# Two-layer block on one core: the third projection chunk's weights asked for and split one place earlier

## The chip, the cores and the metric

One core of a Trainium2 chip runs the whole program. The metric is the device time of one execution in microseconds, the median of several runs. The core's engines are TensorE (PE), VectorE (DVE), ScalarE (ACT), GpSimd (POOL) and SyncE (SP); SP issues nearly all DMAs here and waits ahead of each, in program order.

## The reference, cut to what matters

Two transformer layers with adaptive normalization are followed by a third block. The change lies in the first layer's input projection, over 256 tokens of x and 256 of ctx:

```python
shift, scale, gate = jnp.split(jax.nn.silu(c) @ ada_w[i] + ada_b[i], 3, axis=-1)   # the same for c_ctx
h  = rms_norm(x, pre_g[i]) * (1.0 + scale) + shift      # hc from ctx with the modulation of c_ctx
p  = h @ w_in                                           # i = 0: 1024 x 4096
q, k, v, z = split(p); q, k = apply_rope(q), apply_rope(k)
y  = (diff_attention(q, k, v) * silu(z)) @ w_out
x  = x + gate * rms_norm(y, post_g[i])
```

## The kernel before

**Tiles.** All matrix products run as three products of rounded halves: a weight block is rounded to float32r (`w_hi`, on ACT, L1451), its rest is formed by a subtraction (`w_lo`, on DVE, L2033), and PE multiplies high by high, high by low and low by high. The projection `in0` has 8 chunks of 512 weight columns; a chunk has two halves of 1 MB (512 of the 1024 rows). Halves are numbered through: chunk c has the halves 2c and 2c+1. PE runs a chunk as four units t = 0 to 3 of 24 matmuls (12 with the first half, then 12 with the second). Chunk 0 holds values; chunks 1 to 4 (`BY_FEATURES`) hold queries and keys, whose output has features on partitions (PE lines L873 to L875); chunk 5 holds values again (L884 to L886); 6 and 7 run beside the attention.

**Buffers.** Weights land in `raw`, six slots of 1 MB (`RAW`). Load number n of the list that `loads_plan()` builds goes to slot n mod 6, and SP waits ahead of it until load n-6 has been emptied (`emptied`). A first half counts as emptied when the chunk's last unit has used it (`s_wused`, w_first_half_used), a second half when the last unit has ended (its bank is full), and a modulation half when PE has multiplied it (`s_adaused`, ada_first_half_used, or its bank is full). `w_hi` is a ring of three slots, filled in the order of the halves and freed in the same manner.

**Beside it.** The list also holds the second layer's modulation weights (`ada1` 1 to 3, two halves of 1 MB each), which PE multiplies in `ada_half` (L924) straight behind the last unit of chunks 1, 2 and 3 (`BESIDE_IN0`), and the gate weights `ada0g` 1, which DVE sums in `gate_block` (L2314) in chunks 4 and 5 (`SUMMED_IN0`). The first chunk of the gate weights goes to `kT`, and `ada1` 0 to `xs`, both outside of the ring. Where SP comes to those two is set by two ifs in its loop over the list.

**Order on ACT and DVE.** Each goes through the units with `run_chunk`. Behind unit 0 of chunk c both split half 2c+2 (`unit_in0`), ahead of its last unit half 2c+3 (DVE in chunks 1 and 2 behind unit 2), and at its end up to half 2c+`ahead`. For a unit of chunks 1 to 4, ACT rounds the context part (`round_context`, L1589) when the bank is full, DVE turns the x part (`rotate0`, L2278 to L2288), ACT rounds that (`round_x`, L1582) and DVE forms its rest (`rest_x`, L2267). Both engines take their instructions in program order, so that a split which waits for a landing holds everything behind it.

The load list from number 2 on, with c for a chunk of `in0`, each entry two loads: before c1, ada1 1, c2, ada1 2, c3, ada1 3, c4, ada0g 1, c5, c6, c7.

Of the kernel before, what the change touches and what calls it, by code (L numbers as in the profile page):

```python
# [77 lines left out]
def loads_plan():  # L78

    def both(stage, c):  # L80
        return [(stage, c, h) for h in range(2)]

    plan = []
    for c in range(8):
        plan += both("in0", c)
        for t in range(NT):
            for part in BESIDE_IN0.get((c, t), ()):
                if part:
                    plan += both("ada1", part)
        if c == 4:  # L90
            plan += both("ada0g", 1)
    for stage, chunks in (("out0", 2), ("in1", 5), ("out1", 2), ("in2", 6), ("out2", 2)):
        for c in range(chunks):
            plan += both(stage, c)
            if stage == "in1" and c < 2:
                plan += both("ada1", 4 + c)
    for j in range(FFN_STEPS):
        plan += [("gu", j, 0), ("gu", j, 1)]
        if j > 0:
            plan.append(("down", j - 1, 0))  # L100
    plan.append(("down", FFN_STEPS - 1, 0))
    return plan
# [198 lines left out]
def block_kernel(nc, a, out):  # L301
    loads = loads_plan()
# [6 lines left out]
    with ctx:  # L309
# [242 lines left out]
        def raw_view(n):  # L552
            return raw[:, n % RAW, 0:half_size(loads[n])].rearrange("p (k n) -> p k n", n=half_width(loads[n]))
# [11 lines left out]
        for g, (stage, c, h) in enumerate(halves):  # L565
# [6 lines left out]
            else:  # L572
                key = (stage, c, 1) if stage == "gu" else (stage, c, gemm_tiles(stage, c)[-1])
                b, n = place[key]
# [3 lines left out]
        for g, key in enumerate(halves):  # L578
# [3 lines left out]
            b, n = place[("in1", 2, NT - 1)]  # L582
# [25 lines left out]
        pows, pow_at, n = [], {}, 0  # L608
# [20 lines left out]
        @block.sync  # L629
        def _(sp):  # L630
            

            def load(dst, src, s):
                sp.dma_start(dst, src).then_inc(s, 16)

            def stream(n):

                if n >= RAW:
                    sp.wait_ge(*emptied[n - RAW])
                dst = raw_view(n)  # L640
                parts = half_src(*loads[n])
                if len(parts) == 1:
                    sp.dma_start(dst, parts[0]).then_inc(landed[n % RAW], 16)
                else:
                    for i, part in enumerate(parts):
                        sp.dma_start(dst[:, :, i * FFN_COLS:(i + 1) * FFN_COLS], part).then_inc(landed[n % RAW], 16)


            def modulation(c):
                for h in range(2):  # L650
                    n = 2 * c + h
                    for w, src in enumerate(half_src("ada0", c, h)):
                        sp.dma_start(ada0_bufs[n][:, :, w * 2 * P:(w + 1) * 2 * P], src).then_inc(ada0_landed[n], 16)  # L653

            load(silu_t[0:8, 0, :], a["c"].rearrange("a (k p) -> (a k) p", p=P), s_cin)
            load(silu_t[8:16, 0, :], a["c_ctx"].rearrange("(k p) -> k p", p=P), s_cin)
            load(ident[:], a["k_ident"], s_cin)
            first = half_src(*loads[0])[0]
            modulation(0)
            sp.dma_start(raw_view(0)[:, 0:2, :], first[:, 0:2, :]).then_inc(s_firstin, 16)  # L660
            for t in range(XT):
                load(xs[:, XT + t, :], a["ctx"][0, t * P:(t + 1) * P, :], s_ctxin)
            modulation(1)
            sp.dma_start(raw_view(0)[:, 2:4, :], first[:, 2:4, :]).then_inc(landed[0], 16)
            modulation(2)
            stream(1)
            modulation(3)
            for n in range(2, len(loads)):
                if loads[n] == ("in0", 2, 0):

                    b, at = place[("ada0", 1, 0)]
                    sp.wait_ge(full[b], at + 1)
                    for h in range(2):
                        load(gate_place[h], half_src("ada0g", 0, h)[0], s_gatein)
                if loads[n] == ("ada1", 1, 0):

                    sp.wait_ge(s_xn, xn_base["norm0"] + NT)
                    for h in range(2):
                        load(ada1_place[h], half_src("ada1", 0, h)[0], s_ada1in)
                if loads[n] == ("out0", 1, 0):  # L680

                    b, at = place[("s0", NT * HEADS - 1, 1)]
                    sp.wait_ge(full[b], at + 1)
                    for t in range(NT):
                        src = a["x"] if t < XT else a["ctx"]
                        load(xs[:, t, :], src[0, (t % XT) * P:(t % XT + 1) * P, :], s_again)
                    load(k_flat[:, 0:D], a["ada_b"][0, 2 * D:3 * D].partition_broadcast(P), s_par1)
                    load(k_flat[:, D:2 * D], a["ada_b"][1, 2 * D:3 * D].partition_broadcast(P), s_par1)
                    load(k_flat[:, 2 * D:3 * D], a["post_g"][1].partition_broadcast(P), s_par1)
                    load(k_flat[:, 3 * D:4 * D], a["post_g"][0].partition_broadcast(P), s_par1)  # L690
                if loads[n] == ("out1", 0, 0):

                    sp.wait_ge(s_res, NT)
                    load(gain2, a["norm1_w_2"][0].partition_broadcast(P), s_gain2)
                if loads[n] == ("gu", 0, 0):

                    b, at = place[("ret_s", HEADS - 1)]
                    sp.wait_ge(full[b], at + 1)
                    load(gain3, a["norm2_w_2"][0].partition_broadcast(P), s_gain3)
                if loads[n] == ("in2", 0, 0):  # L700

                    b, at = place[("pv1", XT * HEADS - 1)]
                    sp.wait_ge(full[b], at + 1)
                    load(onehot, a["k_onehot"], s_onehot)
                if loads[n] == ("in2", 3, 0):

                    b, at = place[("bias",)]
                    sp.wait_ge(free[b], at + 1)
                    sp.dma_start(toep_dram, toep).then_inc(s_toepw, 16)
                if loads[n] == ("in2", 5, 0):  # L710

                    sp.wait_ge(s_xn, xn_base["norm2"] + XT)
                    load(decay, a["k_decay"], s_par2)
                    sp.wait_ge(s_toepw, 16)
                    load(gn_wb[:, 0, :], a["ret_gn_w_2"][0].partition_broadcast(P), s_par2)
                    load(gn_wb[:, 1, :], a["ret_gn_b_2"][0].partition_broadcast(P), s_par2)
                    for t in range(XT):
                        band = bass.AP(toep_dram.tensor, t * P, [[1, P], [COLS, HEADS], [1, 256]])
                        load(biasm[:, t], band, s_toepr)
                stream(n)  # L720
            for t in range(XT):
                for c in range(2):
                    r = slice(c * COLS, (c + 1) * COLS)
                    sp.wait_ge(s_outr, 2 * t + c + 1)
                    sp.dma_start(out[0, t * P:(t + 1) * P, r], xs[:, t, r]).then_inc(s_store, 16)
            sp.wait_ge(s_store, 32 * XT)
# [79 lines left out]
        h_base, n = {}, 0  # L806
# [631 lines left out]
        def _(act):  # L1438
# [16 lines left out]
            def run_chunk(stage, c, unit, before_norm=False, ahead=4):  # L1455
                g0 = half_no[(stage, c, 0)]
                tiles = gemm_tiles(stage, c)
                for t in tiles:
                    if t == tiles[-1] and not before_norm:
                        split_through(g0 + 3)  # L1460
                    unit(c, t)
                if not before_norm:
                    split_through(g0 + ahead)
# [180 lines left out]
                    split_through(half_no[("in0", c, 0)] + 2)  # L1644

            for c in range(5):
                run_chunk("in0", c, unit_in0, ahead=3)
            act.wait_ge(s_lamin, 1)
            seq.note(act.activation(lam_s[:, 2:4], lam_s[:, 0:2], ACTF.Exp).then_inc(s_lamout, 1), s_lamout)
            run_chunk("in0", 5, last_in0, before_norm=True)  # L1650
            for p in range(NT * HEADS):
# [5 lines left out]
                n = XT * P if STEPS0[p][0] >= XT else NT * P  # L1657
# [147 lines left out]
            for p in range(XT * HEADS):  # L1805
# [5 lines left out]
                if p % 4 == 3:  # L1811
                    c, t = z_units1[p // 4]
# [210 lines left out]
        def _(dve):  # L2023
# [13 lines left out]
            def run_chunk(stage, c, unit, before_norm=False, ahead=4):  # L2037
                g0 = half_no[(stage, c, 0)]
                tiles = gemm_tiles(stage, c)
                for t in tiles:  # L2040
                    if t == tiles[-1] and not before_norm:
                        split_through(g0 + 3)
                    unit(c, t)
                if not before_norm:
                    split_through(g0 + ahead)
# [287 lines left out]
                    split_through(half_no[("in0", c, 0)] + 2)  # L2333

            for c in range(5):
                run_chunk("in0", c, unit_in0, ahead=3)
            dve.wait_ge(s_late, 16 * N_LATE)
            seq.note(dve.tensor_scalar(sel_r[:], sel[:], 1.0, None, ALU.mult).then_inc(s_v, 1), s_v)
            pairs = lamb[:].rearrange("p (a b) d -> p a b d", a=2)
# [316 lines left out]
            for p in range(XT * HEADS):  # L2656
# [11 lines left out]
                if p in GATED_BESIDE1:  # L2668
                    c, t = GATED_BESIDE1[p]
# [409 lines left out]
```

## Time and profile before

| | us |
|---|---|
| median of 3 runs (777.95 to 778.5) | 778.44 |
| the profiled execution's own time | 778.1 |
| its span, first to last instruction | 776.1 |
| PE busy / DVE busy / ACT busy | 763.7 / 553.0 / 392.1 |

The profile is that of one execution. Its span leaves out what lies ahead of the first instruction and behind the last, 2.0 us here. Busy time of PE says how long it had matmuls in flight. A place where an engine sat idle is given in brackets at the instruction behind it, with what released it.

### The profile page before, as it was taken

The numbers are of one execution on the slowest core, as the hardware profiler recorded it, in microseconds if no ns is written. First come the engines' busy times: TensorE is split into PE (matmuls) and PEld (weight loads), VectorE is DVE, ScalarE is ACT, GpSimd is POOL, SyncE is SP. The second block draws the span as 40 slices with busy tenths as digits, with TensorE's granted clock in tenths as the row PEclk, the third lists the DMA queues.
The fourth block names the chain that finished last, engine by engine and source line by source line (L and its number), as shares of the span: only waits on it lengthen the run. The fifth ranks groups of instructions, "written<-read, shape, count | busy, mean of one in ns | idle before, by whom it ended". The sixth has DMA issues, their size and how long they took to land.

```text
span 776.1 us, 11232 instructions
## 1 busy us (share of the span) xinstructions
PE 763.7 (98%) x4137; PEld 614.3 (79%) x4137; DVE 553.0 (71%) x990; ACT 392.1 (51%) x749; POOL 42.0 (5%) x55
## 2 busy tenths in 40 slices
PE   8999999999999999999999999999999999999998
PEld 6777777877777888867888888787788888888886
DVE  3546998987677867599767776998977554554553
ACT  4542123238788765556566656634544444434341
POOL 1020000000001010111100002200100000000000
PEclk9999999999999999999999999999999999999999
DMA  9997355333000085149221144952325855665511
GB/s 319 359 397 257 132 217 195 116 119 115 1 1 1 1 333 206 57 164 351 93 72 56 49 149 171 366 206 104 113 68 173 271 163 166 209 207 180 208 61 55
DMA packets 72409, 125.71 MB, mean 162 GB/s; under 512 B 2858, under 2 KB 36860, under 8 KB 71204
## 3 DMA queue, kind: packets, MB, share of 16 engines
q1 hardware_dynamic: 71520, 123.00, 46.0%
q10 hardware_dynamic: 388, 1.08, 0.4%
q0 software_dynamic: 448, 0.92, 0.3%
q8 instruction: 34, 0.56, 0.3%
q14 instruction: 19, 0.16, 0.1%
HBM read 123.92 MB, written 1.06 MB: 161 GB/s over the span
## 4 chain that ended last, share of the span: by engine, by line
PE 69%; DVE 17%; SPq 5%; DMA 3%; ACT 3%; issue 2%; POOL 0%; DVEq 0%; ACTq 0%
PE psum L884 14%; PE psum L886 13%; PE psum L885 13%; DVE w_lo L2033 5%; PE psum L1093 3%; DMA raw<-in_a_w_in 3%; PE psum L1118 3%; SPq L653 3%; PE psum L1414 3%; PE psum L1413 3%; PE psum L1412 3%; PE psum L1010 3%; PE psum L1189 2%; PE psum L873 2%; PE psum L874 2%
## 5 line engine op out<-in xcount | busy, mean ns | idle before, releaser
L885 PE MATMUL psum<-w_lo,act_hi 128*128 128x512 f32 (+1 forms) x624 | 242.1, 388 | 0.0
L884 PE MATMUL psum<-w_hi,act_hi 128*128 128x512 f32 (+1 forms) x584 | 236.3, 405 | 1.2 <-DVE w_lo L2033 0.8
L886 PE MATMUL psum<-w_hi,act_lo 128*128 128x512 f32 (+1 forms) x584 | 226.8, 388 | 0.0
L2033 DVE TENSOR_TENSOR w_lo<-raw,w_hi 128x2048 fp32r<-128x2048 f32 (+1 forms) x68 | 153.2, 2260 | 65.0 <-ACT w_hi L1451 65.0
L1451 ACT ACTIVATE w_hi<-raw 128x2048 fp32r<-128x2048 f32 (+1 forms) x72 | 136.2, 1895 | 68.1 <-PE psum L886 30.2
L884 PEld LDWEIGHTS psum<-w_hi,act_hi 128*128 128x128 f32 x584 | 109.7, 188 | 33.7 <-issue 11.4
L885 PEld LDWEIGHTS psum<-w_lo,act_hi 128*128 128x128 f32 x624 | 117.5, 188 | 20.1
L886 PEld LDWEIGHTS psum<-w_hi,act_lo 128*128 128x128 f32 x584 | 109.6, 188 | 23.2
L2002 POOL TENSOR_TENSOR rstd<-ms,half_neg 128x1 f32<-128x1 f32 (+3 forms) x38 | 35.5, 937 | 519.1 <-DVE ms L2074 519.1
L873 PE MATMUL psum<-act_hi,w_hi 128*128 128x512 f32 x128 | 50.6, 396 | 3.2 <-DVE w_lo L2033 3.2
L874 PE MATMUL psum<-act_lo,w_hi 128*128 128x512 f32 x128 | 49.9, 390 | 0.0
L875 PE MATMUL psum<-act_hi,w_lo 128*128 128x512 f32 x128 | 49.8, 389 | 0.0
L1612 ACT ACTIVATE sc<-psum,nmax 128x512 f32<-128x512 f32 (+1 forms) x64 | 36.7, 586 | 20.6 <-DVE nmax L2355 20.6
L1527 ACT ACTIVATE sc<-psum 128x512 f32<-128x512 f32 (+1 forms) x59 | 30.7, 522 | 16.5 <-PE psum L1010 9.3
L2355 DVE TENSOR_REDUCE nmax<-psum 128x2 f32<-128x1024 f32 (+1 forms) x32 | 30.4, 954 | 10.4 <-PE psum L1093 10.3
L1413 PE MATMUL psum<-w_lo,act_hi 128*128 128x512 f32 x88 | 34.2, 389 | 0.0
L1958 ACT ACTIVATE sc<-psum 128x256 f32<-128x256 f32 x22 | 8.4, 383 | 50.6 <-PE psum L886 50.6
L873 PEld LDWEIGHTS psum<-act_hi,w_hi 128*128 128x128 f32 x128 | 24.0, 188 | 11.8 <-DVE w_lo L2033 4.5
L1412 PE MATMUL psum<-w_hi,act_hi 128*128 128x512 f32 x80 | 31.2, 390 | 0.0
L1414 PE MATMUL psum<-w_hi,act_lo 128*128 128x512 f32 x80 | 31.1, 389 | 0.0
L1010 PE MATMUL psum<-ident,sc 128*128 128x128 f32 x184 | 29.6, 274 | 0.4 <-ACT sc L1913 0.4
L1118 PEld LDWEIGHTS psum<-vbuf,sc 128*128 128x128 f32 x192 | 26.1, 191 | 3.9 <-ACT sc L1527 0.9
(302 smaller groups left out, 1126.6 us busy)
## 6 DMA issues: line engine op xcount, KB each, us to landing
raw<-in_a_w_in SPq DMA_DIRECT2D x15, 1024.0 KB, 7.3
raw<-in_ada_w SPq DMA_DIRECT2D x12, 1024.0 KB, 5.2
raw<-in_w_out SPq DMA_DIRECT2D x12, 1024.0 KB, 5.7
raw<-in_w_gate SPq DMA_DIRECT2D x22, 512.0 KB, 4.1
raw<-in_w_up SPq DMA_DIRECT2D x22, 512.0 KB, 5.1
raw<-in_w_down SPq DMA_DIRECT2D x11, 1024.0 KB, 5.0
raw<-in_b_w_in SPq DMA_DIRECT2D x10, 1024.0 KB, 7.8
raw<-in_w_in SPq DMA_DIRECT2D x10, 1024.0 KB, 5.8
```

Source lines behind the costliest of these rows:

```text
L873: pe.matmul(o, hi[:, tile_cols(t)], act_hi[:, k, :], start=(k == 0), stop=False)
L874: pe.matmul(o, hi[:, tile_cols(t)], act_lo[:, k, :], start=False, stop=False)
L875: mm = pe.matmul(o, lo[:, tile_cols(t)], act_hi[:, k, :], start=False, stop=(k == KT - 1))
L884: pe.matmul(oh, x_hi, hi, start=(k == 0), stop=False)
L885: pe.matmul(o[:, 0:n], x_hi, lo, start=False, stop=False)
L886: mm = pe.matmul(oh, x_lo, hi, start=False, stop=(k == KT - 1))
L1010: mm = pe.transpose(o[:, tile_cols(i)], src[:, tile_cols(i)], ident[:])
L1412: pe.matmul(oh, x_hi, hi, start=(j == 0 and i == 0), stop=False)
L1413: pe.matmul(o, x_hi, lo, start=False, stop=False)
L1414: mm = pe.matmul(oh, x_lo, hi, start=False, stop=(last and i == 1))
L1451: ins = act.activation(hi, weights, ACTF.Copy)
L2033: ins = dve.tensor_tensor(rest, weights, hi.bitcast(F32), ALU.subtract)
```

## The change

It moves the loads of chunks 2, 3 and 4 one place forward in the list, each ahead of the modulation weights `ada1` 1, 2 and 3. The list from number 2 on is then c1, c2, ada1 1, c3, ada1 2, c4, ada1 3, ada0g 1, c5, c6, c7. The issues of the gate weights to `kT` and of `ada1` 0 to `xs` are moved behind chunk 2's two loads, the gate weights first. On ACT and DVE `ahead` is 4 in chunk 0 and 3 as before in chunks 1 to 4, so that half 4 (chunk 2's first) is rounded and its rest formed at the end of chunk 0 and no longer behind unit 0 of chunk 1.

```diff
 def loads_plan():
...
     for c in range(8):
-        plan += both("in0", c)
+        if c == 0 or c - 1 not in range(1, 4):
+            plan += both("in0", c)
+        if c in range(1, 4):
+            plan += both("in0", c + 1)
         for t in range(NT):
...
             for n in range(2, len(loads)):
-                if loads[n] == ("in0", 2, 0):
+                if loads[n] == ("ada1", 1, 0):
 
                     b, at = place[("ada0", 1, 0)]
                     sp.wait_ge(full[b], at + 1)
                     for h in range(2):
                         load(gate_place[h], half_src("ada0g", 0, h)[0], s_gatein)
-                if loads[n] == ("ada1", 1, 0):
-
                     sp.wait_ge(s_xn, xn_base["norm0"] + NT)
                     for h in range(2):
                         load(ada1_place[h], half_src("ada1", 0, h)[0], s_ada1in)
...
             for c in range(5):
-                run_chunk("in0", c, unit_in0, ahead=3)
+                run_chunk("in0", c, unit_in0, ahead=3 if c else 4)
```

The last change stands twice, once in ACT's program and once in DVE's.

SP's queue from chunk 1's loads to chunk 3's, before (`in_a_w_in` are chunks of `in0`; `in_ada_w` of 128x2048 is modulation, of 128x4x512 gate weights):

```order
L643 DMA raw<-in_a_w_in 128x4x512 x2
L634 DMA xs<-in_ada_w 128x2048 [waits xn_ready]
L634 DMA xs<-in_ada_w 128x2048
L643 DMA raw<-in_ada_w 128x2048 x2
L634 DMA kT<-in_ada_w 128x4x512 [waits bank6_full]
L634 DMA kT<-in_ada_w 128x4x512
L643 DMA raw<-in_a_w_in 128x4x512 [waits w_first_half_used]
L643 DMA raw<-in_a_w_in 128x4x512 [waits bank5_full]
```

The same place with the change:

```order
L646 DMA raw<-in_a_w_in 128x4x512 x4
L637 DMA kT<-in_ada_w 128x4x512 [waits bank6_full]
L637 DMA kT<-in_ada_w 128x4x512
L637 DMA xs<-in_ada_w 128x2048 [waits xn_ready]
L637 DMA xs<-in_ada_w 128x2048
L646 DMA raw<-in_ada_w 128x2048 [waits w_first_half_used]
L646 DMA raw<-in_ada_w 128x2048 [waits bank5_full]
```

Chunk 2's halves have come to stand right behind chunk 1's, with no wait, and the modulation weights `ada1` 1 have come behind them, with the waits for chunk 0.

Further down the same queue, before, from the loads that wait for chunk 2 to chunk 5's (`ada1` 3, c4, ada0g 1, c5):

```order
L643 DMA raw<-in_ada_w 128x2048 [waits w_first_half_used]
L643 DMA raw<-in_ada_w 128x2048 [waits bank5_full]
L643 DMA raw<-in_a_w_in 128x4x512 [waits ada_first_half_used] x2
L643 DMA raw<-in_ada_w 128x4x512 [waits w_first_half_used]
L643 DMA raw<-in_ada_w 128x4x512 [waits bank5_full]
L643 DMA raw<-in_a_w_in 128x4x512 [waits ada_first_half_used]
L643 DMA raw<-in_a_w_in 128x4x512 [waits bank6_full]
```

With the change, from the loads that wait for chunk 2 on (`ada1` 2, c4, ada1 3, ada0g 1, c5):

```order
L646 DMA raw<-in_ada_w 128x2048 [waits w_first_half_used]
L646 DMA raw<-in_ada_w 128x2048 [waits bank5_full]
L646 DMA raw<-in_a_w_in 128x4x512 [waits ada_first_half_used] x2
L646 DMA raw<-in_ada_w 128x2048 [waits w_first_half_used]
L646 DMA raw<-in_ada_w 128x2048 [waits bank5_full]
L646 DMA raw<-in_ada_w 128x4x512 [waits ada_first_half_used] x2
L646 DMA raw<-in_a_w_in 128x4x512 [waits w_first_half_used]
L646 DMA raw<-in_a_w_in 128x4x512 [waits bank5_full]
```

The slot of each pair has changed its former owner: `ada1` 2 now waits for chunk 2, `ada1` 3 for chunk 3, and chunk 5 for chunk 4, where before they waited for chunk 1, chunk 2 and `ada1` 3.

## Rows read from the trace of the kernel before

**Rows 1.** The page: engines, busy us (share of the span) and instructions.

```profile
PE 763.7 (98%) x4137; PEld 614.3 (79%) x4137; DVE 553.0 (71%) x990; ACT 392.1 (51%) x749; POOL 42.0 (5%) x55
```

**Rows 2.** Timeline of PE: start us, us, instructions, [idle before <-releaser].

```profile
55.30 0.50 PE L873 MATMUL psum<-act_hi,w_hi 128*128 128x512 f32 x1 [0.81 <-DVE w_lo L2033]
...
76.31 1.90 PE L924 MATMUL psum<-raw,cstat 128*32 128x512 f32 x16
...
82.69 0.50 PE L873 MATMUL psum<-act_hi,w_hi 128*128 128x512 f32 x1 [1.54 <-DVE w_lo L2033]
...
101.96 1.92 PE L924 MATMUL psum<-raw,cstat 128*32 128x512 f32 x16
...
107.72 0.50 PE L873 MATMUL psum<-act_hi,w_hi 128*128 128x512 f32 x1 [0.85 <-DVE w_lo L2033]
...
126.99 1.92 PE L924 MATMUL psum<-raw,cstat 128*32 128x512 f32 x16
```

**Rows 3.** The chain of waits, 43 to 108 us: start us, us, what.

```profile
43.52 22.79 DMA raw<-in_a_w_in
66.33 1.93 ACT w_hi L1451
...
105.47 2.21 DVE w_lo L2033
```

**Rows 4.** Timeline of SP: the issues of six loads.

```profile
99.34 0.34 SPq L643 DMA_DIRECT2D raw<-in_ada_w  x1
...
102.06 0.34 SPq L643 DMA_DIRECT2D raw<-in_ada_w  x1
...
124.37 0.37 SPq L643 DMA_DIRECT2D raw<-in_ada_w  x1
...
127.09 0.37 SPq L643 DMA_DIRECT2D raw<-in_ada_w  x1
...
148.74 0.37 SPq L643 DMA_DIRECT2D raw<-in_a_w_in  x1
...
151.46 0.37 SPq L643 DMA_DIRECT2D raw<-in_a_w_in  x1
```

**Rows 5.** DMA issues, us to landing: issued from 99 us, 124 us and 148 us.

```profile
raw<-in_ada_w SPq DMA_DIRECT2D x2, 1024.0 KB, 4.9
...
raw<-in_ada_w SPq DMA_DIRECT2D x2, 1024.0 KB, 5.1
...
raw<-in_a_w_in SPq DMA_DIRECT2D x2, 1024.0 KB, 5.2
```

**Rows 6.** Busy time of PE, PEld, DVE, ACT, POOL by stretch; then granted clock, DMA share, GB/s.

```profile
43.00:66.00 23.00, 22.19 (x101) 18.13 (x100) 10.63 (x18) 8.89 (x13) 5.36 (x10) 1.00 1.03 393
```

**Rows 7.** Timeline of ACT: its first instruction of chunk 1; the rounding of half 10.

```profile
58.35 0.38 ACT L1589 ACTIVATE round_q<-psum 128x256 fp32r<-128x256 f32 x1 [5.01 <-PE psum L875]
...
135.41 1.92 ACT L1451 ACTIVATE w_hi<-raw 128x2048 fp32r<-128x2048 f32 x1
```

**Rows 8.** Timeline of DVE: chunk 1's start; rests of halves 10, 11; first attention step.

```profile
58.77 0.42 DVE L2278 TENSOR_TENSOR sc<-psum,sc 128x256 f32<-128x256 f32 x1 [3.52 <-ACT round_q L1589]
...
138.47 2.28 DVE L2033 TENSOR_TENSOR w_lo<-raw,w_hi 128x2048 fp32r<-128x2048 f32 x1
...
150.89 2.28 DVE L2033 TENSOR_TENSOR w_lo<-raw,w_hi 128x2048 fp32r<-128x2048 f32 x1
...
173.87 0.75 DVE L2370 SCALAR_TENSOR_TENSOR sc<-sc,rinv 128x512 f32<-128x512 f32 x1
```

**Rows 9.** Timeline of PE: the first attention turn.

```profile
174.68 0.66 PE L1010 MATMUL psum<-ident,sc 128*128 128x128 f32 x4
```

**Rows 10.** Timeline of PE: the matmuls that keep it awake at the start.

```profile
1.46 6.29 PE L1018 MATMUL psum<-w_hi 128*128 128x512 f32 x16 [1.46 <-DVE w_hi L2142]
...
11.10 2.33 PE L1018 MATMUL psum<-w_hi 128*128 128x512 f32 x9
```

**Rows 11.** Busy time by stretch, 0 to 7 us; the third last number is the granted clock.

```profile
0.00:7.00 7.00, 5.54 (x14) 4.38 (x15) 1.10 (x5) 1.72 (x3) 0.35 (x6) 1.00 0.71 229
```

More of the change, by code:

```diff
@@ L2335, in _ @@
             for c in range(5):
-                run_chunk("in0", c, unit_in0, ahead=3)
+                run_chunk("in0", c, unit_in0, ahead=3 if c else 4)
             dve.wait_ge(s_late, 16 * N_LATE)
```

## The prediction

> **What bounds the kernel now.** I read the page's busy times first: PE is busy for 763.7 of 776.1 us [rows 1], so any wait of PE is paid in full and little else can be won. The timeline of PE comes next. In the stage of the change it has three waits for a rest `w_lo`: 0.81 us at 55.30 (chunk 1's second half), 1.54 us at 82.69 (chunk 2's, half 5) and 0.85 us at 107.72 (chunk 3's, half 7) [rows 2]. The chain of waits says where the last two come from: chunk 2's first half, asked for at 43.52, lands 22.79 us later; ACT then rounds it at 66.33, and from there DVE works without a pause up to the rest that ends at 107.68 [rows 3]. So a late landing puts DVE behind. The reader should also see what lies on the other side: loads of 1 MB further down the ring are issued the moment PE empties their slot, two at a time and 2.72 us apart, and they land 4.9 to 5.2 us later [rows 4, 5]. Whoever gets a slot that PE has only just emptied has that latency ahead of him.
>
> **Chunk 2's earlier landing.** Its halves pass six loads of 1 MB. In that stretch the queue moved 393 GB/s [rows 6], 2.7 us for each, so half 4 lands near 66.3 - 6 x 2.7 = 50 us, and half 5 some 3 us behind. The bytes up to 69 us are the same, in another order. `ada1` 1 now lands last, at 66 and 69 us, and PE multiplies it in the 1.9 us up to 78.2 [rows 2], behind `ada1` 0's 1.9: hidden, with over 5 us to spare. The gate weights now go out ahead of `ada1` 0 and land some 5 us earlier than they did: hidden too.
>
> **Half 4 split at chunk 0's end.** The same rounding and subtraction, no work added. Ahead of their first instructions of chunk 1, at 58.35 and 58.77, ACT had 5.01 and DVE 3.52 us of idle time [rows 7, 8], room for the 1.92 and the 2.28 us of one split. So it costs nothing; had that room been gone, 2.28 us of DVE. Half 5 then waits for its `w_hi` slot alone, free when PE has used chunk 1's first half, 2.72 us ahead of its end. That end is at 78.2 less two times 1.9, so 74.4, and the slot is free at 71.7; with 1.92 and 2.28 the rest is ready at 76, or a few tenths more, against a need at 78.2 + 2.7 = 80.9. The wait of 1.54 us goes. Chunk 2 took 23.75 us (78.2 to 101.96), where one without a wait takes 22.15 (128.91 to 151.46, less 0.4 for a transpose), so the term is **-1.6 us**. The wait at 55.30 is for half 3, which the change doesn't touch.
>
> **`ada1` 2 behind chunk 2.** This is what the change adds. Load 10 now sits in the slot of load 4, half 4, where before the pair sat behind chunk 1. It is issued when PE's last unit has used half 4, which was at 99.34 and is now at 97.7; its other half when chunk 2 ends, 102.06, now 100.5 [rows 4]. Each lands 4.9 us later [rows 5]: 102.6 and 105.4. PE wants both at 100.4, straight behind chunk 2. It is done with the second at 105.4 + 0.95 = 106.3, where before it was done at 103.88 [rows 2]: 2.4 us late, **+4.0** on top of the -1.6. On SP, chunk 4's loads stand behind these waits as they did before.
>
> **Chunk 3.** PE comes to its second half at 106.3 + 2.7 = 109.0. Half 7's rest was ready at 107.7 even with DVE behind [rows 3], so the wait at 107.72 goes: 23.1 us (103.88 to 126.99) less 22.15, **-1.0**. Chunk 3 ends 1.4 late.
>
> **`ada1` 3 behind chunk 3.** The same again. The issues at 124.37 and 127.09 become 125.8 and 128.5 [rows 4], landing takes 5.1 [rows 5], so the second lands at 133.6 and PE is done at 134.6 against 128.91: 5.7 late, **+4.3**.
>
> **Chunk 5 behind chunk 4.** Half 10 (load 18) takes the slot of half 8 and waits for chunk 4's last unit. Before, it had landed when ACT rounded it at 135.41 [rows 7]. It is now issued at 148.74 + 5.7 = 154.4 [rows 4] and lands at 159.6 [rows 5]. But ACT and DVE come to it behind unit 0 of chunk 4, near 141 us, and both stand there: ACT rounds until 161.6, DVE subtracts until 164.0. PE has the banks for chunk 4 and ends it at 157.2. It waits until 164.0, **+6.8**. Behind the waiting subtraction stand on DVE the turns of units 1 and 2, the modulation sums and two gate sums, and then half 11's rest. From the end of half 10's rest (140.75) to the end of half 11's (153.17) there was work without a pause, 12.4 us [rows 8]. So half 11's rest is ready at 176.4 (its landing, 151.46 + 5.7 + 5.2 = 162.4, is earlier), and PE wants it at 164.0 + 2.7 = 166.7: **+9.7**. Next to pay is the first attention step. DVE is 176.4 - 153.17 = 23.2 us late there, its product (end 174.62) moves to 197.8 [rows 8], and PE, which turned it at 174.68 [rows 9], is 22.2 late: **+1.0**. From there on every engine and queue has the same lag, and the later loads wait for the same owners as before.
>
> **The clock.** The granted clock is 1.00 in the rows, and the wait of 1.54 us did not lower it. The only slow matmuls are those at the start, after PE had done nothing: 16 take 6.29 us, where 9 later ones take 2.33 [rows 10], though the granted clock reads 1.00 (2.4 GHz) there too [rows 11]. At 0.23 us each and a tail of 0.2 the 16 would take 3.9, so such a start costs 2.4 us. No row shows a pause of 7 or 10 us in the middle: between 0 and 2.4 us each (a gain is excluded, the clock is at its higher level). I take 2.4 for the two long ones, which resemble the idle start most. The first is covered, since PE waits for half 11 anyway; of the second the 1.0 us above is covered: **+1.4**. For the pauses at `ada1` 2 and 3, about 2 us twice with short multiplies between, the nearest row is that of 1.54 us: 0.
>
> The Trainium skill (TensorE: Matmul & The Clock Gate, "Why this matters for your kernels") warns that an idle pause between bursts of matmuls drops TensorE to half rate. By it the two long waits bring a slow restart, in agreement with the value taken; that it reaches the shorter ones is the fourth case below. The Trainium skill (DMA: Bandwidth & Descriptors, "Anatomy of one DMA") has a fit of about 2.0 us plus the bytes over 436 GB/s for one transfer, as an estimate 4.4 us for 1 MB; the rows say 4.9 to 5.2, and 4.4 in place of them would take 2.0 us off the sum.
>
> **Sum.** -1.6 + 4.0 - 1.0 + 4.3 + 6.8 + 9.7 + 1.0 + 1.4 = 24.6. On the profiled execution's 778.1 us this gives 802.7; the median of the runs is 0.3 above it, **803.0 us**. With no clock loss it is 801.6.
>
> **The rivals.**
> 1. The forecast, as worked out: 801 to 804.5 us, chance 0.76.
> 2. The loads hide after all, and only the two waits go: 778.4 - 1.6 - 1.0 = 775.8, faster. It is decided at the slot of `ada1` 2: its second half would have to land by 101.4, so be issued by 96.5, ahead of PE's last use of half 5. For it speaks that PE took both pairs without a wait before; against it the named wait in SP's queue. Chance 0.03.
> 3. The modulation waits come, chunk 5's don't, as its splits are passed by other work: 778.4 + 5.7 = 784.1. Against it: both engines take their program in order. Chance 0.03.
> 4. The clock also falls in the two modulation pauses, so that chunks 3 and 4 start slowly with nothing to cover it: 803.0 + 2 x 2.4 = 807.8. For it: PE has some 2 us of short multiplies in 6 there. Against: the row of 1.54 us. Chance 0.13.
> 5. The change doesn't do what it says: half 5's rest is late as before, since DVE has more ahead of it than I count, and the -1.6 fails: 804.6. Chance 0.04.
>
> That leaves 0.01 for no change; a measurement of this kernel can tell about 0.2% (1.6 us) from none. Cases 1, 4 and 5 are slower, and case 3 too. The range is 799.0 to 808.5: downward to 2.6 us under the sum without clock loss, for shorter latencies in three places and a DVE that catches up some, and upward to case 4. Faster 0.03, the same 0.01, slower 0.96.
>
> **What the profile after would show.** If right: half 4 landed near 50 us and no wait of PE at 82; PE waiting four times for DMA `raw<-in_ada_w`, some 2 us each, behind chunks 2 and 3; ACT idle for nearly 20 us ahead of a `w_hi` at about 160; one wait of PE for `w_lo` of about 7 us and one of about 10, near 157 and 167; the first attention turn at 198 to 200. The prediction is wrong if PE has no wait at `ada_half`, if half 10 is rounded before 150, or if the stretch behind the first attention turn grows or shrinks by over 1 us.

## The result, and the profile after

The changed kernel takes 806.43 us (median of 5 runs, 805.52 to 807.08) against 778.44 us (777.95 to 778.62) before: a ratio of 1.036, 95% interval 1.0346 to 1.0375, 28.0 us slower. The profiled execution took 807.08 us with a span of 805.0, where that of before took 778.1 with 776.1; the two traces differ by 28.9 us. Lines in it are one or three higher than before (L873 is L874, L924 is L925, L2033 is L2034, SP's L643 is L646).

First the waits of PE in the changed kernel (who, for whom: us in total, times, longest us):

```profile
PE psum L885 <- DVE w_lo L2034: 15.1, 3, 7.5
PE psum L925 <- DMA raw<-in_ada_w: 8.0, 4, 2.4
...
PE psum L874 <- DVE w_lo L2034: 0.8, 1, 0.8
```

Of the three waits of the stage [rows 2] one is left, the one for half 3 at 55 us. In place of the other two there are four waits for the landing of modulation weights, 8.0 us, and two long ones at the start of chunk 5 (the third of that line is one of 0.8 us far behind this stage, which the kernel before has as well). The timeline of PE places them:

```profile
102.07 1.18 PE L925 MATMUL psum<-raw,cstat 128*32 128x512 f32 x8 [2.36 <-DMA raw<-in_ada_w]
104.86 1.93 PE L925 MATMUL psum<-raw,cstat 128*32 128x512 f32 x8 [1.61 <-DMA raw<-in_ada_w]
106.73 0.80 PE L874 MATMUL psum<-act_hi,w_hi 128*128 128x512 f32 x1
...
132.48 1.06 PE L925 MATMUL psum<-raw,cstat 128*32 128x512 f32 x8 [2.29 <-DMA raw<-in_ada_w]
135.23 1.94 PE L925 MATMUL psum<-raw,cstat 128*32 128x512 f32 x8 [1.68 <-DMA raw<-in_ada_w]
137.09 0.80 PE L874 MATMUL psum<-act_hi,w_hi 128*128 128x512 f32 x1
...
168.69 0.76 PE L885 MATMUL psum<-w_hi,act_hi 128*128 128x512 f32 x1 [7.48 <-DVE w_lo L2034]
181.04 0.80 PE L885 MATMUL psum<-w_hi,act_hi 128*128 128x512 f32 x1 [6.89 <-DVE w_lo L2034]
...
203.46 0.60 PE L1011 MATMUL psum<-ident,sc 128*128 128x128 f32 x4
```

Each pair of modulation halves, done without a wait at 101.96 and 126.99 before [rows 2], now waits for its first and again for its second half. The eight multiplies of the second half also take 1.93 us, as long as sixteen took before. SP's timeline and the DMA issues of the same kernel, single loads each (us from issue to landing last), show whose slots they waited for:

```profile
97.02 0.34 SPq L646 DMA_DIRECT2D raw<-in_ada_w  x1
...
127.50 0.34 SPq L646 DMA_DIRECT2D raw<-in_ada_w  x1
...
158.53 0.37 SPq L646 DMA_DIRECT2D raw<-in_a_w_in  x1
161.24 0.37 SPq L646 DMA_DIRECT2D raw<-in_a_w_in  x1
```

```profile
raw<-in_ada_w SPq DMA_DIRECT2D x1, 1024.0 KB, 5.0
...
raw<-in_ada_w SPq DMA_DIRECT2D x1, 1024.0 KB, 4.9
...
raw<-in_a_w_in SPq DMA_DIRECT2D x1, 1024.0 KB, 5.8
...
raw<-in_a_w_in SPq DMA_DIRECT2D x1, 1024.0 KB, 6.4
```

They are issued at the places of [rows 4], the moment that PE's last unit has used a half, but are now the loads that come next. Chunk 5's two land 5.8 and 6.4 us after their issue, where before they took 5.2 [rows 5]. What hangs on half 10 stands in the timelines of ACT and DVE:

```profile
164.31 1.91 ACT L1452 ACTIVATE w_hi<-raw 128x2048 fp32r<-128x2048 f32 x1 [19.00 <-DMA raw<-in_a_w_in]
```

```profile
166.25 2.29 DVE L2034 TENSOR_TENSOR w_lo<-raw,w_hi 128x2048 fp32r<-128x2048 f32 x1 [17.92 <-ACT w_hi L1452]
...
178.70 2.28 DVE L2034 TENSOR_TENSOR w_lo<-raw,w_hi 128x2048 fp32r<-128x2048 f32 x1
...
201.68 0.75 DVE L2371 SCALAR_TENSOR_TENSOR sc<-sc,rinv 128x512 f32<-128x512 f32 x1
```

ACT stood 19.0 us and DVE 17.9 us ahead of half 10, with the banks of units 1 to 3 of chunk 4 full behind them. From one rest to the next DVE again took 12.45 us (166.25 to 178.70), as before (138.47 to 150.89 [rows 8]).

The last view is the busy time by stretch (PE, PEld, DVE, ACT, POOL; then the granted clock, where 0.50 is the lower level of 1.2 GHz):

```profile
92.00:102.80 10.80, 8.44 (x43) 6.20 (x41) 10.24 (x19) 3.48 (x5) 0.00 (x0) 1.00 0.43 149
102.90:109.70 6.80, 5.19 (x19) 2.60 (x16) 5.51 (x11) 0.42 (x1) 0.00 (x0) 0.50 0.96 370
109.80:133.50 23.70, 21.41 (x98) 16.68 (x96) 15.86 (x30) 6.40 (x9) 0.00 (x0) 1.00 0.20 75
133.70:140.40 6.70, 5.17 (x16) 2.84 (x17) 1.61 (x4) 0.42 (x1) 0.00 (x0) 0.50 0.92 351
...
164.40:174.50 10.10, 5.46 (x12) 3.80 (x12) 7.71 (x16) 4.89 (x6) 0.00 (x0) 0.50 0.71 268
178.00:184.80 6.80, 3.76 (x9) 3.00 (x10) 6.48 (x13) 0.69 (x2) 0.00 (x0) 0.50 0.00 0
185.00:400.00 215.00, 213.40 (x1191) 168.87 (x1190) 167.24 (x312) 144.62 (x356) 15.92 (x17) 1.00 0.34 121
```

The clock fell four times, once in each pair of modulation pauses and once in each of the long waits, and nowhere else until the end of the work. In the first pair it is down from 102.9 us, during the first half's eight multiplies, while the second pause only begins at 103.25 (104.86 less 1.61): the fall came behind the first pause, of 2.36 us, alone. In the second pair it came at 133.6, as the second pause began. The same instructions in both traces, as a lag of the changed kernel, beside what the prediction's own times say:

| place | forecast lag | measured lag | measured from |
|---|---|---|---|
| end of chunk 2 | -1.6 | -2.3 | issue at 99.74 against 102.06 |
| start of chunk 3 | +2.4 | +2.9 | 106.73 against 103.81 |
| end of chunk 3 | +1.4 | +3.1 | issue at 130.22 against 127.09 |
| start of chunk 4 | +5.7 | +8.2 | 137.09 against 128.84 |
| end of chunk 4 | +5.7 | +9.8 | issue at 161.24 against 151.46 |
| start of chunk 5 | +12.5 | +17.4 | 168.69 against 151.27 |
| its second half | +22.2 | +27.0 | 181.04 against 153.99 |
| first attention turn | +24.6 | +28.8 | 203.46 against 174.68 |
| end | +24.6 | +28.9 | spans |

Of the first -2.3 us, 0.5 was there at the start of the stage (54.82 against 55.30 at the wait for half 3), which the change doesn't touch. Half 4 was issued at 35.1 us and landed 13.2 us later, near 48; the forecast was near 50.

### The profile page after: what moved, and what is told of

It reads as the page before. It is cut to its first block, busy times and chain, and to the rows that moved or that the text cites. A ratio compares the mean times of both kernels' runs of the same rounds, so it can differ in the third digit from the quotient of the medians.

```text
span 805.0 us, 11232 instructions
## 1 busy us (share of the span) xinstructions
PE 773.4 (96%) x4137; PEld 619.8 (77%) x4137; DVE 553.4 (69%) x990; ACT 393.2 (49%) x749; POOL 41.8 (5%) x55
## 3 DMA queue, kind: packets, MB, share of 16 engines
HBM read 123.92 MB, written 1.06 MB: 155 GB/s over the span
## 4 chain that ended last, share of the span: by engine, by line
PE 82%; DVE 9%; DMA 3%; ACT 3%; SPq 1%; issue 1%; POOL 0%; DVEq 0%; ACTq 0%
PE psum L885 16%; PE psum L887 15%; PE psum L886 15%; PE psum L874 4%; PE psum L875 3%; PE psum L876 3%; PE psum L1094 3%; PE psum L1119 3%; PE psum L1011 3%; DVE w_lo L2034 3%; PE psum L1415 2%; PE psum L1414 2%; PE psum L1413 2%; PE psum L1190 2%; PE psum L925 2%
## 5 line engine op out<-in xcount | busy, mean ns | idle before, releaser
L2034 DVE TENSOR_TENSOR w_lo<-raw,w_hi 128x2048 fp32r<-128x2048 f32 (+1 forms) x68 | 153.1, 2260 | 78.2 <-ACT w_hi L1452 78.2
L874 PE MATMUL psum<-act_hi,w_hi 128*128 128x512 f32 x128 | 51.8, 405 | 0.8 <-DVE w_lo L2034 0.8
L874 PEld LDWEIGHTS psum<-act_hi,w_hi 128*128 128x128 f32 x128 | 24.8, 194 | 10.5 <-issue 4.2
```

The lines of the kernel that those rows point to most:

```text
L874: pe.matmul(o, hi[:, tile_cols(t)], act_hi[:, k, :], start=(k == 0), stop=False)
L2034: ins = dve.tensor_tensor(rest, weights, hi.bitcast(F32), ALU.subtract)
```

## The experiments

Theory: the loss is latency at slots that PE has only just emptied (`ada1` 2, `ada1` 3, chunk 5), with DVE's queue behind the waiting split and the clock's falls on top. The ratios below are against the kernel before on the same chip, with 95% intervals.

**The parts of the change.** Four kernels ran together, with the kernel before at 778.07 us.

Only chunk 2 one place ahead in the list, with the early split (against the change):

```diff
-        if c == 0 or c - 1 not in range(1, 4):
+        if c != 2:
             plan += both("in0", c)
-        if c in range(1, 4):
-            plan += both("in0", c + 1)
+        if c == 1:
+            plan += both("in0", 2)
```

> Of the reordered list only chunk 2 is kept one place ahead; from load 8 on the list is that of the kernel before; half 4 is split at chunk 0's end. Theory (the loss is the latency of slots only just emptied, from `ada1` 2 on): no wait at `ada_half`, none for half 5 and half 7, and the two prizes stay: 775.8 us, between 775.3 and 776.5. Rival (moving the gate weights and `ada1` 0 and 1 back costs too): 778 or more, with a wait of PE for `xs` or `raw` near 75 us.

Measured: 792.11 us, ratio 1.0183 [1.0169, 1.0197]. The theory's number was missed by 16.3 us. The rival's level came (778 or more), but not for its reason: PE does not wait for `xs` or `raw` near 75 us. The waits of PE and its timeline:

```profile
PE psum L874 <- DVE w_lo L2034: 13.9, 3, 8.0
```

```profile
106.86 0.76 PE L874 MATMUL psum<-act_hi,w_hi 128*128 128x512 f32 x1 [5.11 <-DVE w_lo L2034]
119.28 0.79 PE L874 MATMUL psum<-act_hi,w_hi 128*128 128x512 f32 x1 [7.99 <-DVE w_lo L2034]
```

The wait for half 5 is gone, but now both halves of chunk 3 are late. My expectation held that a list which is the same from load 8 on has the same waits. It hasn't: a slot's former owner is the load six places earlier. Loads 10 and 11 are chunk 3's here, and loads 4 and 5 had become chunk 2's. SP's timeline shows chunk 3's first load at 97.21, where it went out at 77 before:

```profile
97.21 0.38 SPq L646 DMA_DIRECT2D raw<-in_a_w_in  x1
```

So this is the chunk-5 stall of the change, two chunks earlier: half 6 is split behind unit 0 of chunk 2, so ACT and DVE stand there, and half 7's rest comes 12.5 us behind half 6's.

The same list with the old split (`ahead=3` in both programs):

> The same list, with half 4 split behind unit 0 of chunk 1 as in the kernel before. Theory (the early landing is the gain, the place of the split is not, since DVE idles over 1 us ahead of each unit of chunk 1): 775.9 us, within 0.4 of the run with the early split. Rival (the place of the split matters): a wait for half 5 stays, 777.3 or more.

Measured: 792.22 us, 1.0179 [1.0165, 1.0193]. The level was missed for the reason above; the comparison for which the pair was made holds, 0.1 us between them: the place of the split is worth nothing once half 4 lands early.

The early split alone, in the kernel before:

```diff
-                run_chunk("in0", c, unit_in0, ahead=3)
+                run_chunk("in0", c, unit_in0, ahead=3 if c else 4)
```

> The kernel before with the early split alone. Half 4 lands at 66.3 as before, but ACT and DVE now stand there ahead of unit 0's rounding and turn, so that one turn (3.1 us of DVE) comes behind the split and no longer ahead of it. Theory: the wait at half 5 grows from 1.5 to 4.6 us, 781.5 us. Rival (DVE catches up, or the turn was not on its path): 778.4, the same as before.

Measured: 782.72 us, 1.0058 [1.0045, 1.0070]. PE's timeline has the one wait that was forecast, 4.72 us for 4.6, and a slow stretch behind it (granted clock 0.50 from 85.2 to 91.6). Chunk 2, from its first matmul to the modulation behind it, takes 29.7 us for 23.8: 3.2 are the longer wait, 2.7 the slow stretch. Chunk 3 gives back 1.1, as its own wait for half 7 is gone:

```profile
85.96 0.80 PE L873 MATMUL psum<-act_hi,w_hi 128*128 128x512 f32 x1 [4.72 <-DVE w_lo L2033]
```

```profile
85.20:91.60 6.40, 5.64 (x13) 4.47 (x14) 6.00 (x12) 0.53 (x2) 0.00 (x0) 0.50 0.01 3
```

The new list alone, with the old split:

> The change without its early split: all of the new list, half 4 split behind unit 0 of chunk 1. Theory (all of the loss is the list's): 806.4 us, from 805.5 to 807.1 as the change's own runs. Rival (the early split holds ACT and adds to the loss): 804 or less.

Measured: 806.29 us, 1.0365 [1.0351, 1.0379]. The loss is the list's; the early split adds none that the runs can tell.

**The terms of the sum.** Three more ran together, each against the change (806.43 us), with the kernel before at 778.04 us.

`ada1` 2 and 3 multiplied later, so that their latency has matmuls beside it:

```diff
+MULTIPLIED = {(1, 3): (0, 1), (3, 1): (2,), (4, 0): (3,)}
...
-                for part in BESIDE_IN0.get((c, t), ()):
+                for part in MULTIPLIED.get((c, t), ()):
```

> The change, with PE multiplying `ada1` 2 behind unit 1 of chunk 3 and `ada1` 3 behind unit 0 of chunk 4, so that their latency lies beside matmuls. Theory: the four pauses (8.0 us) and the two falls of the clock behind them go. PE comes to chunk 5 some 2.6 us ahead of the kernel before, half 10's rest is 4.8 us late, half 11's 14.6, a slow restart of 1.8 behind it: 795 us, between 793.5 and 796.5. Rival (the pauses merely hide a later bound, such as DVE): 801 or more.

Measured: 793.72 us, 1.0194 [1.0178, 1.0209]. The waits for `raw<-in_ada_w` are gone, and the clock falls only at chunk 5. That is 12.7 us for the four pauses and what hung on them, and the time is in the range.

The pauses filled with 36 added matmuls into a free bank:

```diff
                     for h in range(2):
+                        if part > 1:
+                            pe.wait_ge(*moved(("in0", 0, 1)))
+                            for _ in range(10 if h == 0 else 8):
+                                pe.matmul(psum[:, 1, :], act_hi[:, 0, 0:P], act_hi[:, 0, :], start=True, stop=True)
                         ada_half("ada1", part, h)
```

> The change, with 10 and 8 matmuls that nothing reads ahead of the first and second half of `ada1` 2 and of `ada1` 3, about as long as the pauses (2.3 and 1.8 us). They are added work. Theory (the clock fell for those pauses and cost some 2.2 to 2.8 us each time): the granted clock stays 1.00 there, the landings are as late, and the time is 801.7 us, between 800.8 and 802.6, faster with 36 matmuls more. Rival (the slow multiplies come of something else): 806.4 or more.

Measured: 803.28 us, 1.0315 [1.0299, 1.0330], 3.15 us under the change, with more work in it. PE's timeline, and two stretches with their granted clock:

```profile
100.08 2.43 PE L1107 MATMUL psum<-act_hi 128*128 128x512 f32 x10
102.51 1.06 PE L925 MATMUL psum<-raw,cstat 128*32 128x512 f32 x8
103.51 2.11 PE L1107 MATMUL psum<-act_hi 128*128 128x512 f32 x8
105.55 1.07 PE L925 MATMUL psum<-raw,cstat 128*32 128x512 f32 x8
```

```profile
100.00:110.00 10.00, 9.99 (x51) 6.35 (x50) 8.88 (x15) 0.84 (x3) 0.00 (x0) 1.00 0.99 382
130.00:140.00 10.00, 9.86 (x50) 6.20 (x49) 3.51 (x9) 0.42 (x1) 0.00 (x0) 1.00 0.83 316
```

The clock stayed at 1.00, and the second half's eight multiplies take 1.07 us for 1.93. The time is 0.7 us above the range given. Part of that is that the filled stretches are longer than the pauses: from the end of the chunk's matmuls to the start of the second multiply they take 5.47 and 5.64 us, where it was 5.15 and 5.04 in the change. That the idle pauses brought the clock down is shown; the size was overstated.

Halves 10 and 11 split at chunk 4's end, in both programs (ACT's `unit_in0` and the helper are shown; DVE's condition `c < 5` becomes `c < 4`):

```diff
-                if t == 0:
+                if t == 0 and c != 4:
                     split_through(half_no[("in0", c, 0)] + 2)
...
                     if t == tiles[-1] and not before_norm:
-                        split_through(g0 + 3)
+                        split_through(g0 + (1 if (stage, c) == ("in0", 4) else 3))
```

> The change, with halves 10 and 11 split at chunk 4's end, so that ACT and DVE do the turns of units 1 to 3 of chunk 4 while half 10 is on its way. Theory (the second long wait, for half 11, is DVE's work queued behind the waiting subtraction): the wait for half 10 stays at 7 to 8 us, that for half 11 goes or is under 1 us, 798 us, between 796.5 and 799.5. Rival (half 11 is late by its own landing): a second wait of 5 us or more, 804 or more.

Measured: 796.96 us, 1.0241 [1.0223, 1.0258], 9.5 us under the change. PE's timeline in chunk 5 has one wait, and none for half 11:

```profile
168.09 0.77 PE L885 MATMUL psum<-w_hi,act_hi 128*128 128x512 f32 x1 [7.05 <-DVE w_lo L2034]
```

Half 11's wait was DVE's work queued behind the waiting subtraction, and not its own landing.

Both repairs together, run later beside the kernel before at 778.40 us:

> The change with both repairs: `ada1` 2 and 3 multiplied later, and halves 10 and 11 split at chunk 4's end. What should be left is the one wait for half 10, with its clock fall. Theory: half 10's rest 4.1 us late as in the run with the later multiplies, a slow restart of up to 3, nothing for half 11: 785 us, between 783.5 and 786.5. If the two parts were not independent, 789 or more.

Measured: 784.44 us, 1.0075 [1.0061, 1.0089]. The two together save 22.0 us, one by one 12.7 and 9.5: the parts add up. What is left, 6.0 us above the kernel before, comes from one long wait, for half 10, and the clock's fall in it:

```profile
154.95 0.77 PE L888 MATMUL psum<-w_hi,act_hi 128*128 128x512 f32 x1 [6.85 <-DVE w_lo L2037]
```

**The landing without the owners.** In the kernel before, only the four loads outside of the ring go behind chunk 2's; the list stays:

```diff
-                if loads[n] == ("in0", 2, 0):
+                if loads[n] == ("ada1", 2, 0):
 
                     b, at = place[("ada0", 1, 0)]
                     sp.wait_ge(full[b], at + 1)
                     for h in range(2):
                         load(gate_place[h], half_src("ada0g", 0, h)[0], s_gatein)
-                if loads[n] == ("ada1", 1, 0):
-
                     sp.wait_ge(s_xn, xn_base["norm0"] + NT)
```

> The kernel before with its old list and its old splits; only the four loads that lie outside of the ring (the gate weights to `kT`, `ada1` 0 to `xs`) are issued behind chunk 2's two. No slot changes its owner. Theory (what counts is chunk 2's landing, and the loss was the owners of the slots): half 4 lands near 55.5 us, the waits for halves 5 and 7 go, no clock falls, no new wait: 775.8 us, between 775.2 and 776.6. Rival (any earlier landing of chunk 2 is paid for by the loads it passes): 778 or more, with DVE waiting for the gate weights or PE for `xs`.

Measured: 774.83 us (774.54 to 774.94), 0.9955 [0.9943, 0.9968] against 778.40 us. It beats both kernels. The waits of PE have one for a rest left in this stage (L871, half 3); the timeline of DVE shows what the passing cost, a wait of 1.06 us for the gate weights, where DVE had time:

```profile
PE psum L871 <- DVE w_lo L2031: 0.8, 1, 0.8
PE psum L882 <- DVE w_lo L2031: 0.8, 1, 0.8
```

```profile
64.72 1.01 DVE L2314 TENSOR_SCALAR gate<-kT,cols 128x512 f32<-128x512 f32 x2 [1.06 <-DMA kT<-in_ada_w]
```

(L882's is the wait of 0.8 us far behind this stage, which the kernel before has as well.) The gain is 3.6 us, the forecast was 2.6; in the traces the lag is -2.15 us from chunk 2's second half and -3.30 from chunk 3's, of which some 0.4 comes from ahead of the stage.

The same with the early split:

> The same with the early split of half 4 at chunk 0's end, which now waits up to 2 us for the landing there. Theory: it fits into ACT's and DVE's idle time ahead of chunk 1 and changes nothing against the run without it: 775.8 us, within 0.5 of it. Rival: another microsecond less.

Measured: 774.92 us, 0.9959 [0.9945, 0.9973], the same as without it.

## Why the prediction came out as it did

The direction and the range held: 806.43 us in 799.0 to 808.5, forecast 803.0. But the forecast's own case, 801 to 804.5 us, which I had at 0.76, did not happen. Rival 4 did, the clock falling in the modulation pauses, which I had at 0.13 and 807.8 us; the range held because it was drawn up to that case.

- **Chunk 2's earlier landing, half 4's split, the two prizes (the terms of -1.6 and -1.0).** Held. No wait at 82 and 107 us; the split as such is worth nothing (0.1 us between two kernels, and 0.1 between two others), and without the landing it costs 4.7 us.
- **`ada1` 2 and 3.** The waits and their owner held: four of 1.6 to 2.4 us, forecast at 2 each. The term that failed is the clock's: "For the pauses at `ada1` 2 and 3 [...] the nearest row is that of 1.54 us: 0." The clock fell in both pairs. From the lags, chunk 3 loses 1.3 us between its start and 109.7 (2.9 to 4.2), and the slow second multiply 0.9: 2.2 us for each pair, 4.4 in all, near the 4.8 of the rival. The nearest row was a pause of 1.54 us; the first pauses of the pairs were of 2.36 and 2.29 us. The run with the pauses filled shows that the idle time brought the falls. I had looked for the danger in two pauses close together, but in the first pair the clock is down 0.35 us ahead of the second pause, so that one did not cause it there (in the run with the new list alone the fall came at 103.8, 0.8 us into the second pause). It stays open how much the eight small multiplies behind the first pause matter, as no run has a pause of 2.3 us ahead of full matmuls. The Trainium skill (TensorE: Matmul & The Clock Gate, "Why this matters for your kernels") warns of idle pauses between bursts of matmuls, and the trace agrees.
- **Half 10.** The wait cost 7.6 us (a lag of 9.8 to 17.4) for 6.8; 0.6 of this is the landing, which took 5.8 us and not 5.2. It is no property of the new list: in the run with the new list alone the same load, issued at 159.12, landed in 5.2 us. The fit that the prediction sets beside its rows (the Trainium skill, DMA: Bandwidth & Descriptors, "Anatomy of one DMA") is for transfers issued by GpSimd; these are SP's and took 4.9 to 6.4 us, where it gives 4.4 as an estimate.
- **Half 11.** 9.6 us (17.4 to 27.0) for 9.7. Held, and the run with the late split shows its cause.
- **The clock behind half 11 and the first attention step.** Forecast +1.0 for DVE and +1.4 for the clock, measured 1.7 for the two. Their sum is off by 0.7, and the split between them as well: PE, restarting slowly, comes 28.8 us late where DVE's product (end 202.43 against 174.62) is 27.8 late. DVE never set the time there.
- **Behind it.** Held: the lag is 28.8 at the first turn and 28.9 at the end.

In the traces the lag is 28.9 us for 24.6, 4.3 more than forecast: 4.4 for the two clock falls and 0.8 for half 10, less 0.7 up to the end of chunk 2 (0.5 of it from before the stage) and 0.7 behind half 11, and 0.5 in small differences. By the medians it is 3.4, as the two profiled executions lie 0.9 us further apart than the medians do. A second thing that I had not seen while forecasting is in the first experiment: I knew the rule of the slots from the change, and still took a list that is equal from some place on for one with equal waits.

## What to carry to other kernels

In a ring of buffers an order of loads is also an order of owners: when two loads change places, the loads one ring length further on (six places here) wait for other owners, and one of them for a slot that is emptied later. So every load that stands a ring length behind a changed place has to be checked against its new owner, and not the moved load alone. Ask for each whether its consumer comes straight behind the owner's last use; if so, its whole latency is exposed, and whatever waits for it in program order on ACT and DVE takes other work with it. Where an early landing is wanted, first move loads that have a place of their own out of its way.

## What the runs showed of the hardware

A pause of 2.36 us, with 0.8 us of small multiplies behind it, lowered the granted clock from 1.00 to 0.50, still ahead of the next pause, of 1.61 us. It stayed there from 102.9 to 109.7 us, with PE busy for 5.19 of these 6.80 us. A pause of 1.54 us between full matmuls [rows 2] did not lower it, nor did one of 0.85; one of 4.72 us did. Filling the pauses with 36 matmuls that nothing reads kept it at 1.00 and made the kernel 3.15 us faster. And the same 1 MB load, chunk 5's first, took 5.2 us to land in the kernel before, 5.8 with the change, and 5.2 again in the run with the new list alone. So the list is not the reason; what is, the runs don't settle.
